# The adaLN modulation's sum over k on VectorE, with one sum over partitions on TensorE per 1,024 columns

## The edit

A part of `ada_w` is now one k with 1,024 columns (half a megabyte); there are 80 parts in ten halves of eight, in three buffers, and the fourth quarter of the two old buffers is the accumulator `ada_acc`. VectorE multiplies each part by `silu(c)`'s column and adds it to the accumulator, in groups of two or three steps (`ada_sums`) between its own instructions of the mixer. After the eighth step TensorE sums the accumulator over the partitions with a matrix of ones (`ada_half`), after the projections that `ADA_AT` names; one half of layer 0 (`ADA_LAST`) comes ahead of the RG-LRU gate matmuls. The first pass stays on TensorE as it was. The gates of the mixer are spread after projection 7 instead of 5.

```diff
-ADA_UNITS = [(n, k) for n, (_, _, part) in enumerate(ADA_PASSES) for k in range(0, KD, 1 if part == "A" else 2)]
+HALVES = [(n, h) for n, (_, _, part) in enumerate(ADA_PASSES) if n for h in range(2 if part == "A" else 1)]
 ADA_BUFS = 2
+ADA_PARTS = 3
 ADA_START = KD
-ADA_SLOTS = {0: (1, 1, 2, 1, 1, 1, 2, 2, 1, 1, 2, 1, 2, 2, 2, 2, 1, 2, 1, 0, 0, 0, 0),
-             1: (0, 0, 0, 1, 1, 1, 1, 1, 1, 1, 0, 1, 1, 0, 1, 0, 1, 0, 1, 0, 0, 0, 0)}
...
+ADA_LAST = N_W
+ADA_AT = {0: {5: 0, 8: 1, 12: 2, 14: 3, 17: 4, 19: 5, ADA_LAST: 6}, 1: {5: 7, 8: 8, 12: 9}}
...
+        ada_acc = ada_w[:, 1, 1024:2048]
+
+        def ada_part(v):
+            p = v % ADA_PARTS
+            return ada_w[:, p // 2, 1024 * (p % 2):1024 * (p % 2) + 1024]
...
# GpSimd's queue
+            def ada_load(v):
+
+                m, k = divmod(v, KD)
+                n, h = HALVES[m]
                 l, i, part = ADA_PASSES[n]
...
+                c = 3 * D * i + (D * h if part == "A" else 2 * D)
+                pool.dma_start(ada_part(v), w[l, :, k, c:c + D]).then_inc(ada_full[v % 2], 16)
...
+            def ada_loads(l, ms):
+
+                for m in ms:
+                    n, h = HALVES[m]
+                    if h == 0:
+                        bias_load(n)
+                    for k in range(KD):
+                        v = KD * m + k
+                        if v >= 2:
+                            pool.wait_ge(ada_full[v % 2], 16 * (v // 2))
+                        if v >= ADA_PARTS:
+                            pool.wait_ge(ada_used, ada_summed((v - ADA_PARTS) // KD) - KD + (v - ADA_PARTS) % KD + 1)
+                        ada_load(v)
+                        if m == ms[0] and k == 2:
+                            clear_moe(l)
+                    if h == 0 and m != ms[0]:
+                        bias_add(n - 1)
...
# VectorE
+            def ada_sums(l, count):
+
+                end = KD * (max(ADA_AT[l].values()) + 1)
+                for v in range(summed[0], min(summed[0] + count, end)):
+                    m, k = divmod(v, KD)
+                    dve.wait_ge(ada_full[v % 2], 16 * (v // 2 + 1))
+                    dve.wait_ge(ada_used, ada_summed(m) - KD + k)
+                    if k == 0:
+                        ins = V.tensor_scalar(ada_acc, ada_part(v), cact[:, k:k + 1], None, ALU.mult)
+                    else:
+                        ins = V.scalar_tensor_tensor(ada_acc, ada_part(v), cact[:, k:k + 1], ada_acc, ALU.mult, ALU.add)
+                    ins.then_inc(ada_used, 1)
+                    summed[0] = v + 1
...
                 for i in range(6):
                     wait_pe_unit(dve, l, U_W + i)
                     conv(i, xbcT, (R_CW, CH_XBC), 2 * i, R_CB, S["conv"])
+                    ada_sums(l, 2)
...
# further groups of two: after the dt input, after the lower bounds, after a_ready, ahead of xdt and after each of the two xdt rounds
...
                     if q in (3, 5, 7):
                         y_group((q - 3) // 2)
+                    ada_sums(l, 3)
                 y_group(3)
+                ada_sums(l, KD)
...
# TensorE
+            def ada_half(m, bank):
+
+                n, h = HALVES[m]
+                pe.wait_ge(ada_rows, n)
+                pe.wait_ge(ada_used, ada_summed(m))
+                for g in range(2):
+                    row = 64 * h + 32 * g
+                    ins = M(bank[row:row + 32, :], ones[:, 0:32], ada_acc[:, 512 * g:512 * g + 512], start=True, stop=True,
+                            skip_group_check=True)
                 ins.then_inc(ada_used, 1)
...
-                for v in ada_units(l, i):
-                    ada_unit(v)
+                if i in ADA_AT[l]:
+                    ada_half(ADA_AT[l][i], pb[2])
...
-                    if i == W_DT - 1:
+                    if i == W_HF:
                         pe.wait_ge(ada_biased, ada_pass(l, 0, "B") + 1)
                         ada_gates(ada_mix, pb[6:8])
...
-                pe.wait_ge(ada_rows, [n + 1 for n, p in enumerate(ADA_PASSES) if p == (l, 1, "B")][0] + (2 if l + 1 < L else 0))
+                pe.wait_ge(ada_rows, ada_passes_done(l, ADA_LAST))
+                if ADA_LAST in ADA_AT[l]:
+                    ada_half(ADA_AT[l][ADA_LAST], pb[6])
                 for k in range(2):
...
                 ins.then_inc(S["gate_mm"], 1)
+                pe.wait_ge(ada_rows, ada_passes_done(l, ADA_LAST + 1))
```

More of the change, by code:

```diff
@@ L144, with ada_summed, ada_turned, ada_ends @@
     ADA_PASSES += [(_l, 1, "A"), (_l, 1, "B")] + ([(_l + 1, 0, "A"), (_l + 1, 0, "B")] if _l + 1 < L else [])
-ADA_UNITS = [(n, k) for n, (_, _, part) in enumerate(ADA_PASSES) for k in range(0, KD, 1 if part == "A" else 2)]
+HALVES = [(n, h) for n, (_, _, part) in enumerate(ADA_PASSES) if n for h in range(2 if part == "A" else 1)]
 ADA_BUFS = 2
+ADA_PARTS = 3
 ADA_START = KD
-ADA_SLOTS = {0: (1, 1, 2, 1, 1, 1, 2, 2, 1, 1, 2, 1, 2, 2, 2, 2, 1, 2, 1, 0, 0, 0, 0),
-             1: (0, 0, 0, 1, 1, 1, 1, 1, 1, 1, 0, 1, 1, 0, 1, 0, 1, 0, 1, 0, 0, 0, 0)}
-def ada_units(l, slot):
-    first = ADA_START + sum(sum(ADA_SLOTS[q]) for q in range(l)) + sum(ADA_SLOTS[l][:slot])
-    return range(first, first + ADA_SLOTS[l][slot])
+ADA_LAST = N_W
+ADA_AT = {0: {5: 0, 8: 1, 12: 2, 14: 3, 17: 4, 19: 5, ADA_LAST: 6}, 1: {5: 7, 8: 8, 12: 9}}
+assert [m for at in ADA_AT.values() for m in at.values()] == list(range(len(HALVES)))
+def ada_summed(m):
+    return ADA_START + (KD + 1) * m + KD
+def ada_turned(m):
+    return ada_summed(m) + 1
+def ada_ends(m):
+    return m + 1 == len(HALVES) or HALVES[m + 1][0] != HALVES[m][0]
 def ada_passes_done(l, slot):
-    u = ada_units(l, slot).start
-    return sum(ada_ends(v) for v in range(u))
+    return 1 + sum(ada_ends(m) for q in range(l + 1) for at, m in ADA_AT[q].items() if q < l or at < slot)
 def ada_pass(l, i, part):
     return ADA_PASSES.index((l, i, part))
-def ada_ends(u):
-    return u + 1 == len(ADA_UNITS) or ADA_UNITS[u + 1][0] != ADA_UNITS[u][0]
-assert sum(sum(s) for s in ADA_SLOTS.values()) == len(ADA_UNITS) - ADA_START
 def slot_of(u):
@@ L634, in _ @@
             act.wait_ge(parts_made, 1)
[L636 to L641, removed]
-            def ada_copies(l, slot):
-                for u in ada_units(l, slot):
-                    if ada_ends(u):
-                        ada_copy(u)
+            def ada_copies(l, slot):
+                m = ADA_AT[l].get(slot)
+                if m is not None and ada_ends(m):
+                    n = HALVES[m][0]
+                    _, i, part = ADA_PASSES[n]
+                    act.wait_ge(ada_used, ada_turned(m))
+                    A((ada_ffn if i else ada_mix)[:, "AB".index(part), :], pb[6 if slot == ADA_LAST else 2][:, :],
+                      ACT.Copy).then_inc(ada_rows, 1)
             for l in range(L):
@@ L749, in _ @@
                     from_unit(W_LG + k, lru_g[:, 2 * k:2 * k + 2, :], ACT.Gelu_apprx_tanh).then_inc(S["w_act"], 1)
+                ada_copies(l, ADA_LAST)
                 decay(1)
@@ L859, in bias_load @@
                 pool.dma_start(rows, src).then_inc(bias_in[b], 16)
-            def ada_load(u):
-                n, k = ADA_UNITS[u]
+            def ada_load(v):
+                m, k = divmod(v, KD)
+                n, h = HALVES[m]
                 l, i, part = ADA_PASSES[n]
[L865 to L874, removed]
+                c = 3 * D * i + (D * h if part == "A" else 2 * D)
+                pool.dma_start(ada_part(v), w[l, :, k, c:c + D]).then_inc(ada_full[v % 2], 16)
             def bias_add(n):
@@ L883, in bias_add @@
                 G.tensor_tensor(rows, rows, ada_bias[:, b, :], ALU.add).then_inc(ada_biased, 1)
[L885 to L893, removed]
             def clear_moe(l):
@@ L936, in _ @@
             pool.wait_ge(first_in[-1], 32)
-            u = ADA_START
             for l in range(L):
-                end = u + sum(ADA_SLOTS[l])
+                ms = list(ADA_AT[l].values())
                 if l:
                     pool.wait_ge(S["conv"], 1)
[L942 to L946, removed]
+                ada_loads(l, ms)
+                bias_add(HALVES[ms[-1]][0])
                 if l + 1 < L:
@@ L1070, in sums_lo @@
                     V.tensor_tensor(ylo[:, c], pb[6 + half][:, :], yhi[:, c].bitcast(fp32), ALU.subtract).then_inc(S["y_lo"], 1)
+            summed = [0]
+            def ada_sums(l, count):
[10 more added lines that the diff above has]
+                    summed[0] = v + 1
             V.memset(eps[:, :], EPS).then_inc(parts_made, 1)
@@ L1495, in _, with ada_unit @@
             M, TR = nc.tensor.matmul, nc.tensor.transpose
[L1497 to L1509, removed]
-                for g in range(4):
-                    kk = k if part == "A" else k + g // 2
-                    ins = M(pb[2][32 * g:32 * g + 32, :], cact[:, kk:kk + 1].broadcast_to([P, 32]), w[:, 512 * g:512 * g + 512],
-                            start=k == 0, stop=ada_ends(u), skip_group_check=True)
+            def ada_unit(k):
```

(9 more changed lines are left out.)

## The computation

```python
c_act = jax.nn.silu(c)                       # c: (1, 1024)
for l in range(2):
    mod = c_act @ ada_w[l] + ada_b[l]        # ada_w[l]: (1024, 6144), fp32, 24 MB
    sh_m, sc_m, g_m, sh_f, sc_f, g_f = jnp.split(mod, 6, axis=-1)
    h = modulate(rms_norm(x, norm_mix_w[l]), sh_m, sc_m)
    mix = hybrid_mixer(h, w_in[l], ...)      # h @ w_in[l] (1024 x 5648), SSD, HGRN2, RG-LRU, @ w_out[l]
    x = x + g_m[:, None, :] * mix
    h = modulate(rms_norm(x, norm_ffn_w[l]), sh_f, sc_f)
    x = x + g_f[:, None, :] * moe_ffn(h, ...)
return rms_norm(x, final_norm_w)
```

## Baseline

| | before |
|---|---|
| median of 3 runs | 1763.2 us |
| the profiled execution | 1763.34 us |
| its span | 1761.5 us |
| mean granted TensorE clock | 0.949 |
| busy: TensorE / VectorE / ScalarE / GpSimd | 1601.3 / 529.2 / 368.3 / 71.3 us |
| stretch 100 to 140 us: TensorE / VectorE busy | 40.00 / 3.31 us |
| stretch 180 to 220 us: TensorE / VectorE busy | 39.52 / 4.47 us |
| stretch 260 to 300 us: TensorE / VectorE busy | 34.45 / 29.18 us |

### Its profile

One profiled execution on the slowest core, in us unless ns is written; L12 is line 12 of the kernel. 1 busy time (PEld: TensorE's weight loads), 2 busy tenths in 40 slices (PEclk: granted clock), 3 DMA queues, 4 the chain that ended last, 5 costly groups with the idle time before them and its releaser, 6 DMA issues.

```text
span 1761.5 us, 22315 instructions
## 1 busy us (share of the span) xinstructions
PE 1601.3 (91%) x8046; PEld 933.8 (53%) x8047; DVE 529.2 (30%) x1096; ACT 368.3 (21%) x706; POOL 71.3 (4%) x245
## 2 busy tenths in 40 slices
PE   4999998989989999888979999898998999888984
PEld 2767785454434444443457788655444444344442
DVE  1412167343322222212234213763322222211213
ACT  1124235121111111111121233512111111111111
POOL 0111100000021000000000000000002100000000
PEclk8999999989999999999979999997999999999998
DMA  9876741187999999999967643206699999999994
GB/s 366 290 281 243 261 143 54 38 303 247 400 408 410 391 410 409 409 409 409 405 186 267 200 159 120 82 29 224 233 400 409 409 396 402 409 405 409 409 407 171
DMA packets 177474, 528.87 MB, mean 300 GB/s; under 512 B 18768, under 2 KB 64056, under 8 KB 173264
## 3 DMA queue, kind: packets, MB, share of 16 engines
q1 hardware_dynamic: 163856, 481.47, 72.0%
q0 software_dynamic: 8064, 42.00, 6.1%
q10 hardware_dynamic: 5440, 3.90, 0.7%
HBM read 526.27 MB, written 1.05 MB: 299 GB/s over the span
## 4 chain that ended last, share of the span: by engine, by line
PE 73%; DMA 14%; DVE 7%; ACT 3%; issue 2%; ACTq 0%; SPq 0%; DVEq 0%
PE pb L1611 18%; PE pb L1664 13%; PE pb L1580 10%; PE pb L1675 5%; PE pb L1622 5%; PE pb L1574 5%; PE pb L1823 4%; DMA ring_rest<-in_exp_down 4%; DMA ring_first<-in_exp_down 4%; DMA ring<-in_exp_down 4%; PE pb L1512 2%; PE pb L1596 2%; DMA ada_w<-in_ada_w 1%; PE pb L1834 1%; PE pb L1641 1%
## 5 line engine op out<-in xcount | busy, mean ns | idle before, releaser
L1611 PE MATMUL pb<-ring,xe 128*32 128x512 f32 (+2 forms) x1056 | 251.6, 613 | 13.1 <-DMA ring<-in_exp_up 6.8
L1580 PE MATMUL pb<-hT,ring 128*128 128x256 f32 x1024 | 235.8, 391 | 5.8 <-DVE pcol L1097 5.8
L1580 PEld LDWEIGHTS pb<-hT,ring 128*128 128x128 f32 x1024 | 198.7, 196 | 48.9 <-issue 18.0
L1021 DVE SCALAR_TENSOR_TENSOR h<-sg,wslot,pb 128x256 f32<-128x256 f32 x56 | 26.9, 480 | 439.9 <-ACT sg L609 399.8
L1664 PE MATMUL pb<-ring,hidT 128*64 128x512 f32 (+2 forms) x480 | 134.7, 693 | 25.0 <-DMA ring_first<-in_exp_down 13.4
L1070 DVE TENSOR_TENSOR ylo<-pb,yhi 128x512 fp32r<-128x512 f32 x112 | 77.4, 691 | 244.2 <-ACT yhi L632 244.2
L1611 PEld LDWEIGHTS pb<-ring,xe 128*32 128x32 f32 (+2 forms) x1056 | 76.8, 131 | 120.6 <-issue 120.0
L1611 PE MATMUL pb<-ada_w,xe 128*32 128x512 f32 (+2 forms) x432 | 139.3, 604 | 1.3 <-DMA ring_rest<-in_exp_up 1.3
L1622 PE MATMUL pb<-pick,xthi 128*128 128x256 f32 x480 | 134.2, 314 | 1.9 <-issue 1.7
L1611 PE MATMUL pb<-ring_rest,xe 128*64 128x512 f32 (+2 forms) x448 | 130.9, 596 | 2.2 <-DMA ring<-in_exp_up 2.2
L609 ACT ACTIVATE sg<-pb 128x256 f32<-128x256 f32 x60 | 22.9, 385 | 503.5 <-PE pb L1611 490.4
(11 more groups left out here) (343 smaller groups left out, 1776.6 us busy)
## 6 DMA issues: line engine op xcount, KB each, us to landing
ring<-in_exp_gate SPq DMA_DIRECT2D x132, 512.0 KB, 13.4
ring<-in_exp_up SPq DMA_DIRECT2D x132, 512.0 KB, 15.4
ring<-in_exp_down SPq DMA_DIRECT2D x60, 1024.0 KB, 16.3
ring<-in_w_in SPq DMA_DIRECT2D x44, 1024.0 KB, 6.0
ada_w<-in_ada_w POOLq DMA_DIRECT2D x40, 1024.0 KB, 7.4
ring_rest<-in_exp_down SPq DMA_DIRECT2D x40, 1024.0 KB, 16.7
ring_rest<-in_exp_gate SPq DMA_DIRECT2D x56, 512.0 KB, 13.8
ring_rest<-in_exp_up SPq DMA_DIRECT2D x56, 512.0 KB, 15.6
```

The source lines that it names most:

```text
L1021: V.scalar_tensor_tensor(h[:, 0, :], sg[:, 0, :], wslot[:, :], pb[4][:, DE:2 * DE], ALU.mult, ALU.mult).then_inc(S["h_ready"], 1)
L1580: ins = M(bank[:, T * c:T * c + T], w, hT[:, k, :], start=k == 0, stop=k == KD - 1)
L1611: ins = M(pb[4][room * side:room * side + room, :], xe[:, q // 2, kk, at:at + room], w[:, :, k, :], start=kk == 0, stop=kk == KD - 1)
```

## Expected

TensorE was taken to set the pace in the mixer's projections. Terms of -28.5 us, -3 us and +8.7 us summed to -22.8 us; with 2 us left for late loads, about 1742 us, range 1729 to 1758 us.

## Timing with the edit

Change in run time: +0.42%.

The changed kernel is slower. Its median is 1765.2 us (1761.02 to 1773.21, 20 runs) against 1758.64 us for the kernel before (1753.68 to 1766.01, 20 runs); the ratio is 1.0042 with a 95% interval of 1.0029 to 1.0055.

The account below looks back on a forecast made before the run.

Parts of the forecast that it names:

- late loads: Ahead of convolutions in the mixer: 2 us left for loads that come late, on top of the sum of -22.8 us.
- TensorE's relief: Mixer's projections: forty units at about 0.95 us leave TensorE, ten sums over partitions cost 9.5 us; net -28.5 us.
- The 3 us of waits for loads: Mixer: TensorE sat idle up to 8.9 us for the modulation's loads, of which 3 us counted as real gain.
- The row of 8.9 us: Profile row cited in the prediction: TensorE idle up to 8.9 us for the modulation's one-megabyte loads.
- most of it fits under the projections: Mixer: most of VectorE's 99 us hides behind 7 us of matmuls, 2.5 us per convolution slot, 3.7 per SSD slot.
- the last five steps of layer 0 do not fit: Straight before layer 0's gating: five VectorE steps, 6.2 us, plus some 2.5 us for loads, give 8.7 us back.
- The rival named in the prediction: SSD loop: slow half-megabyte loads hold VectorE ahead of mask products; eight slots lose some 7 us each, about 1795 us; chance 0.09.

## Afterwards

### Why the prediction was wrong

The forecast was 1742 us, 22.8 us less by its sum (before 2 us for late loads) than the 1763.2 us it started from, and the kernel became 6.6 us slower. The start was a median of three runs and lay 4.6 us above that of twenty, which is a small part of the miss. Point by point:

**TensorE's relief was sized rightly.** The forecast took out 40 units at 0.95 us and charged ten sums over partitions at 0.95 us. The sums took 1.01 us each. In layer 1, where TensorE never waited at a mask product, this price gives 8.6 us (twelve units less three sums). Up to its gating the layer became 7.0 us shorter in one pair of traces and 8.0 us in the other. The mixer as a whole became 9.1 and 9.8 us shorter; the 2 us in excess lie behind the gating, where neither kernel has a unit. With the second accumulator and the last half moved to layer 1, layer 0's gating came 19.8 us before that of the kernel before, against 20.9 us by this price. The 3 us of waits for loads were right too: in layer 0 of the kernel before, TensorE's matmuls with the modulation's weights waited 2.5 and 2.0 us for them, and in the changed kernel there is no such wait. (The row of 8.9 us counts the waits of weight loads with those of matmuls.)

**The step that failed: "most of it fits under the projections", with nothing charged for the hand-over of the accumulator.** By VectorE's time it does fit: a loop slot has 3.7 us of steps behind 7 us of matmuls. But there is one accumulator, and the first step of a half waits until TensorE, at the end of a projection, has summed the half before it. Where a group of steps began with such a first step, the mask product that TensorE wanted next was behind the whole group. TensorE waited 10.6 us at three mask products in layer 0. It then ran slower for a while: after the wait of 4.90 us the next decay matmuls took 1.71 us in place of 0.89 us, with a granted clock of 0.66 between 150 and 160 us, which is a mix of its two levels, 1.2 and 2.4 GHz, after 1.00 in the ten microseconds before. The Trainium skill ("TensorE: Matmul & The Clock Gate", in "What's actually happening") has the gate's ratio set by how busy TensorE has been; by that rule a short wait costs more than itself, and the trace agrees here, with 3.0 us on the four pieces from 151.35 to 163.29 us (11.95 us in place of 8.93 us in the round after it, by 0.84, 0.29, 0.89 and the 6.91 us of its projection). With a second accumulator the waits at mask products fell to 3.6 us in one place, the gating came 11.6 us earlier, and the kernel took 1749.23 us. The wait is written in the diff, in VectorE's count of what has been used; the forecast asked which buffers were free and never who had the accumulator.

**The term that was mis-sized: "the last five steps of layer 0 do not fit", 8.7 us.** The place and the number of the steps were right: five stand between the last piece of `y` and the gating. The size was not. Moving this last half to layer 1, all steps still done, brought the gating from 245.73 to 230.53 us, so the tail was 15.2 us. Behind `y` it was 12.7 us: 6.4 us of steps, as forecast, and 6.3 us of waits for loads in place of 2.5 us. The other 2.5 us are ahead of `y`, whose last piece came at 232.34 us in place of 229.81 us, behind three more steps of that half. The hand-over is not what makes this tail: with two accumulators 13.7 us stood behind `y`, and with seven of eight steps cut to 8 columns 14.1 us, nearly all of it waits for loads.

**Main cause of the measured outcome.** Two things cost layer 0 more than TensorE had given up there: the hand-over of the one accumulator between VectorE and TensorE, and the last half straight ahead of the gating. Start of layer 0's gating, and the kernel's median, for the four arrangements (the kernel before: 239.60 us, 1758.64 us):

| | last half in layer 0 | last half in layer 1 |
|---|---|---|
| one accumulator | 245.73 us, 1765.2 us | 230.53 us, 1755.3 us |
| two accumulators | 234.12 us, 1749.23 us | 219.76 us, 1739.75 us |

At the gating the hand-over costs 11.6 or 10.8 us and the place of the last half 15.2 or 14.4 us, nearly the same whether the other is there or not; together 26.0 us, where 8.7 us had been charged and 20 us were gained. Of the medians, 25.5 us are in these two things: the kernel without them has a ratio of 0.9882 (0.9849 to 0.9916) to the kernel before, against 1.0042 for the change as made. Its time, 1739.75 us, is near the forecast of 1742 us by luck: that kernel has little of the hand-over's cost and none of the tail, and the forecast had the tail in it, too small.

**Not in the forecast at all**: the expert stages, which the change leaves alone, took 8.6 and 9.4 us longer in two pairs of traces, more than the whole loss of 6.4 and 5.0 us between their spans. With both repairs they took 535.35 and 542.84 us in one trace, as in the kernel before (535.38 and 542.49 us), so the 80 steps or loads as such are not what lengthens them. About 2.5 us of it in one of the traces is a stretch of low granted clock (0.63) at the first gathers; the cause of the rest is not settled.

**The rival named in the prediction** had the mechanism half right: VectorE does wait in order, ahead of the mask products. It blamed loads as slow as 7.4 us and priced it at eight slots of 7 us. Half a megabyte landed in 5.0 us in the median, and three slots lost 10.6 us in all. Its price was also high by its own figures: three parts at 7.4 us each, two in flight, are about 11 us and not 16 us. The Trainium skill ("DMA: Bandwidth & Descriptors", "Anatomy of one DMA") gives each such load a fixed part of about 2.0 us beside its bytes; the trace agrees in kind, as half the bytes took two thirds of the time. The rival's cause is real in the tail, where loads took 6.3 and 5.1 us in the changed kernel, and 6.5 to 7.1 us with two accumulators.

**VectorE's work itself** was the smaller part. With seven of eight steps cut to 8 columns, layer 0's gating came 5.1 us earlier, at 240.59 us, and still later than the 239.60 us of the kernel before.

**The range** of 1729 to 1758 us allowed for no way but late loads for VectorE's program to stop TensorE. A change that puts 80 links between two engines in order deserved a wider one.

### What to carry to other kernels

When a sum moves from one engine to another, write down who may write the accumulator and when it is read, just as for the buffers of the loads: a single accumulator read at fixed places of the reader's program turns work that would fit into bursts that begin at those places. Look for what stands behind such a burst in the same engine's program, and never put the last burst straight ahead of the point where the chain passes to that engine. Price such a last burst by how often its loads land (here one in 3 to 4 us), and not by the steps alone. If a free buffer allows it, take turns between two accumulators, and put what is left over in the next stage with idle time.

### What the runs showed of the hardware that was not expected

The first step of each half, a multiply by a column from one tensor, took 0.75 us over 128x1024 fp32, and the multiply-add with two tensors 1.28 us. The Trainium skill ("VectorE: DVE Perf Modes", "What auto-detection actually checks") lets a single source with its destination in SBUF run in a double-rate mode, while a two-source operation reaches only the double rate of 16-bit tensors; the trace agrees, at 0.75 against 1.28 us.

Expert stages without any changed instruction took 3.5 to 5.9 us longer in the changed kernel, in both layers and in two pairs of traces; what ties them to the change is not shown, and two traces of one kernel differed by up to 2.5 us in such a stage. Times of stages should be read from two traces of each kernel before such a stage is held to be the same.
